# Expert order taken from a table: two prefetched experts, then those of several blocks, then the rest

## The diff under test

The table on the chip gets a second ordering. An expert's place in it is computed on VectorE: experts 0 and 1 come first (their weights are prefetched), then all experts with more than one block, in the order of their numbers, then the others. The constant `settled` is 0 for experts 0 and 1, and 1 for the others. The table of blocks now names the expert through this order, its first block follows from the places, and a new part (`ORDER_AT`) names the expert at each place, from which SyncE takes the address of each load. The table's matmul carries four rows of 64 where it carried two, and VectorE copies them out. The blocks' own work is unchanged. A few scratch areas move.

```diff
--- before.py
+++ after.py
@@ -84,10 +84,13 @@
 MAX_BLOCKS = 64
 
 
+ORDER_AT = MAX_BLOCKS + 2 + NEXP
+
+
 CONST_WIDTHS = [("ident", 128), ("causal", 128), ("blockcausal", 64),
                 ("cos", 3 * 32), ("sin", 3 * 32), ("decay", 3 * 16), ("chunk_decay", 16),
                 ("window", 256), ("cache_mask", 128), ("new_mask", 8 * 64),
-                ("iota", 64), ("before", 128), ("ones", 128), ("k_batch", 4), ("row", 1), ("stack", 32)]
+                ("iota", 64), ("before", 128), ("ones", 128), ("k_batch", 4), ("row", 1), ("stack", 32), ("settled", 32)]
 FIRST_CONSTS = 128
 EARLY_COLS = 16 + KD
 CONST_AT = {}
@@ -170,7 +173,7 @@
     stat = sb("stat", [P, 96])
     ARENA = 5888
     arena = sb("arena", [P, ARENA])
-    table_i = sb("table_i", [1, MAX_BLOCKS + 2 + NEXP], I32)
+    table_i = sb("table_i", [1, ORDER_AT + NEXP], I32)
     top_i = sb("top_i", [P, 3, 8], U32)
     ps = ctx.enter_context(nc.psum_tensor("ps", [P, 8, HALF], FP32))
 
@@ -243,9 +246,15 @@
     slot_of = cut(448, 3, NEXP)
     rtmp = cut(544, 3, NEXP)
     slot_base = cut(640, MAX_BLOCKS)
-    of_block = cut(704, 2)
+    of_block = cut(704, 4)
     n_of = cut(768, NEXP)
     cum_of = cut(800, NEXP)
+    several = cut(4832, 2, NEXP)
+    cum_several = cut(4896, 2, NEXP)
+    rest_before = cut(4960, NEXP)
+    ends = cut(5024, 2, NEXP)
+    sources = cut(5088, 2, NEXP)
+    chosen = cut(5152, 2, 2, NEXP)
     sel_now = cut(1408, 2, 3)
     gate_now = cut(1416, 3)
     gate_last = cut(1424, 3)
@@ -264,14 +273,14 @@
 
     b1_parts = consts[:, FIRST_CONSTS:FIRST_CONSTS + D].bitcast(BF16)
     bias_rows, bias_rest = [cut(0, D), cut(D, D), cut(0, D)], cut(3 * D, D)
-    passed = cut(4736, 2, NEXP)
+    passed = cut(4768, 2, NEXP)
     hot = cut(3456, 3, TOPK * NEXP)
     hot_gate = cut(3968, 3, TOPK * NEXP)
     top = cut(4480, 3, 8)
     top_at = cut(4512, 3, 8)
     top_gate = cut(4544, 3, TOPK)
     top_sum = cut(4560, 3)
-    table_rows = cut(4608, 2, MAX_BLOCKS)
+    table_rows = cut(1536, 4, MAX_BLOCKS)
 
     after_router = xT[:, :, :].rearrange("p k t -> p (k t)")
     y_parts = after_router[:, 0:3 * HALF // 2].bitcast(BF16).rearrange("p (n c) -> p n c", n=3)
@@ -456,19 +465,26 @@
         def blocks_before(e):
             return sp.value_load(table_i[0:1, bass.ds(MAX_BLOCKS + 1 + e, 1)], min_val=1, max_val=MAX_BLOCKS)
 
+        def expert_at(place):
+            return sp.value_load(table_i[0:1, bass.ds(ORDER_AT + place, 1)], min_val=0, max_val=NEXP - 1)
+
         with sp.Fori(0, NEXP // 4 - 1) as g:
             for u in range(4 * EXPERT_UNITS):
                 if u % EXPERT_UNITS == 0:
                     blocks = blocks_before(4 * g + (u // EXPERT_UNITS + 1))
                 e, j = divmod(u + SLOTS, EXPERT_UNITS)
+                if j == 0 or u == 0:
+                    expert = expert_at(4 * g + e)
                 sp.wait_ge(unit_used, EXPERT_UNITS * blocks + u % EXPERT_UNITS)
-                sp.dma_start(ring[:, u % SLOTS, :], ins["w_moe"][bass.ds(4 * g + e, 1), j, :, :].rearrange("a p n -> p (a n)")).then_inc(unit_in[u % SLOTS], 16)
+                sp.dma_start(ring[:, u % SLOTS, :], ins["w_moe"][bass.ds(expert, 1), j, :, :].rearrange("a p n -> p (a n)")).then_inc(unit_in[u % SLOTS], 16)
         for u in range(4 * EXPERT_UNITS - SLOTS):
             if u % EXPERT_UNITS == 0:
                 blocks = blocks_before(NEXP - 4 + u // EXPERT_UNITS + 1)
             e, j = divmod(u + SLOTS, EXPERT_UNITS)
+            if j == 0 or u == 0:
+                expert = expert_at(NEXP - 4 + e)
             sp.wait_ge(unit_used, EXPERT_UNITS * blocks + u % EXPERT_UNITS)
-            sp.dma_start(ring[:, u % SLOTS, :], ins["w_moe"][NEXP - 4 + e, j, :, :]).then_inc(unit_in[u % SLOTS], 16)
+            sp.dma_start(ring[:, u % SLOTS, :], ins["w_moe"][bass.ds(expert, 1), j, :, :].rearrange("a p n -> p (a n)")).then_inc(unit_in[u % SLOTS], 16)
         for t in range(2):
             sp.wait_ge(final_ready, t + 1)
             sp.dma_start(outs["y_prompt"][t * P:(t + 1) * P, :], R[:, t, :]).then_inc(stored, 16)
@@ -1364,25 +1380,43 @@
             done(X.scalar_tensor_tensor(out=n_of, in0=counted, scalar=float(BLOCK * m), in1=n_of, op0=ALU.is_gt, op1=ALU.add))
         done(X.tensor_tensor_scan(out=cum_of, data0=ones[:, 0:NEXP], data1=n_of, initial=0.0, op0=ALU.mult, op1=ALU.add))
 
-        done(X.tensor_scalar(passed[:, 0, :], cum_of, const("row"), None, ALU.is_le))
-        done(X.tensor_tensor(passed[:, 1, :], passed[:, 0, :], n_of, ALU.mult))
-        done(X.tensor_reduce(of_block, passed, AX.X, ALU.add))
-        done(X.tensor_scalar(of_block[:, 0:1], of_block[:, 0:1], float(NEXP - 1), None, ALU.min))
+        done(X.tensor_tensor(several[:, 1, :], n_of, const("settled"), ALU.is_gt))
+        done(X.tensor_tensor(several[:, 0, :], several[:, 1, :], n_of, ALU.mult))
+        for a in range(2):
+            done(X.tensor_tensor_scan(out=cum_several[:, a, :], data0=ones[:, 0:NEXP], data1=several[:, a, :], initial=0.0, op0=ALU.mult, op1=ALU.add))
+        done(X.tensor_tensor(rest_before, cum_of, cum_several[:, 0, :], ALU.subtract))
+        both_rows = [P, 2, NEXP]
+        totals = cum_several[:, :, NEXP - 1:NEXP].to_broadcast(both_rows)
+        rest_rows = rest_before.unsqueeze(1).to_broadcast(both_rows)
+        done(X.tensor_tensor(ends, totals, rest_rows, ALU.add))
+        done(X.tensor_tensor(cum_several, cum_several, ends, ALU.subtract))
+        done(X.tensor_tensor(cum_several, cum_several, several[:, 1:2, :].to_broadcast(both_rows), ALU.mult))
+        done(X.tensor_tensor(ends, ends, cum_several, ALU.add))
+        done(X.tensor_copy(sources[:, 0, :], iota[:, 0:NEXP]))
+        done(X.tensor_tensor(sources[:, 1, :], ends[:, 0, :], n_of, ALU.subtract))
+
+        done(X.tensor_scalar(passed[:, 1, :], sources[:, 1, :], const("row"), None, ALU.is_le))
+        done(X.scalar_tensor_tensor(out=passed[:, 0, :], in0=ends[:, 0, :], scalar=const("row"), in1=passed[:, 1, :], op0=ALU.is_gt, op1=ALU.mult))
+        done(X.tensor_scalar(passed[:, 1, :], ends[:, 1, :], const("row"), 1.0, ALU.subtract, ALU.is_equal))
+        chosen_rows = [P, 2, 2, NEXP]
+        done(X.tensor_tensor(chosen, passed.unsqueeze(2).to_broadcast(chosen_rows), sources.unsqueeze(1).to_broadcast(chosen_rows), ALU.mult))
+        done(X.tensor_reduce(of_block, chosen.rearrange("p a b e -> p (a b) e"), AX.X, ALU.add))
         done(X.tensor_scalar(of_block[:, 1:2], of_block[:, 1:2], const("row"), -float(BLOCK), ALU.subtract, ALU.mult))
 
-        done(X.tensor_tensor(table_rows, ident[:, 0:MAX_BLOCKS].unsqueeze(1).to_broadcast([P, 2, MAX_BLOCKS]),
-                             of_block.unsqueeze(2).to_broadcast([P, 2, MAX_BLOCKS]), ALU.mult), diag_ready)
+        done(X.tensor_tensor(table_rows, ident[:, 0:MAX_BLOCKS].unsqueeze(1).to_broadcast([P, 4, MAX_BLOCKS]),
+                             of_block.unsqueeze(2).to_broadcast([P, 4, MAX_BLOCKS]), ALU.mult), diag_ready)
 
         pick_slots()
 
         aux_filled(dve, "table")
-        table = aux_bank("table")[:, 0:2 * MAX_BLOCKS].rearrange("p (a g) -> p a g", a=2)
+        table = aux_bank("table")[:, 0:4 * MAX_BLOCKS].rearrange("p (a g) -> p a g", a=4)
         done(X.tensor_copy(slot_base, table[:, 1, :]))
-        X.tensor_copy(table_i[0:1, 0:MAX_BLOCKS], table[0:1, 0, :]).then_inc(used("table"), 1)
+        done(X.tensor_copy(table_i[0:1, 0:MAX_BLOCKS], table[0:1, 0, :]))
+        done(X.tensor_copy(table_i[0:1, ORDER_AT:ORDER_AT + NEXP], table[0:1, 2, 0:NEXP]))
+        X.tensor_copy(table_i[0:1, MAX_BLOCKS + 1:MAX_BLOCKS + 1 + NEXP], table[0:1, 3, 0:NEXP]).then_inc(used("table"), 1)
         aux_taken(dve, "table")
         done(X.tensor_copy(table_i[0:1, MAX_BLOCKS:MAX_BLOCKS + 1], cum_of[0:1, NEXP - 1:NEXP]))
-        done(X.tensor_copy(table_i[0:1, MAX_BLOCKS + 1 + NEXP:], cum_of[0:1, NEXP - 1:NEXP]))
-        done(X.tensor_tensor(table_i[0:1, MAX_BLOCKS + 1:MAX_BLOCKS + 1 + NEXP], cum_of[0:1, :], n_of[0:1, :], ALU.subtract), table_ready)
+        done(X.tensor_copy(table_i[0:1, MAX_BLOCKS + 1 + NEXP:ORDER_AT], cum_of[0:1, NEXP - 1:NEXP]), table_ready)
 
         dve.wait_ge(top_exp, 1)
         done(X.tensor_reduce(top_sum, top_gate, AX.X, ALU.add))
@@ -1917,7 +1951,7 @@
         gather_first()
         pe.wait_ge(diag_ready, 1)
         aux_free("table")
-        mm(aux_bank("table")[:, 0:2 * MAX_BLOCKS], ones[0:MAX_BLOCKS, :], table_rows[0:MAX_BLOCKS].rearrange("p a g -> p (a g)"),
+        mm(aux_bank("table")[:, 0:4 * MAX_BLOCKS], ones[0:MAX_BLOCKS, :], table_rows[0:MAX_BLOCKS].rearrange("p a g -> p (a g)"),
            start=True, stop=True).then_inc(aux_ready, 1)
         for name in ("lg2", "pos", "table"):
             aux_taken(pe, name)
@@ -2024,6 +2058,7 @@
     c["ones"][:] = 1
     c["row"][:, 0] = p
     c["stack"][:] = p[:, None] % NEXP == np.arange(NEXP)
+    c["settled"][:, 2:] = 1
     c["k_batch"][:64] = q[:, None] // STEPS % 4 == np.arange(4)[None, :]
```

## The program it belongs to

```python
def moe(x, router_w, router_b, w1, b1, w2, b2):
    T, D = x.shape
    logits = (x @ router_w).astype(jnp.float32) + router_b.astype(jnp.float32)
    top_v, top_i = lax.top_k(logits, TOP_K)
    gates = jax.nn.softmax(top_v, axis=-1)
...
    def expert_block(args):
        xblk, e = args
        hdn = xblk @ w1[e] + b1[e]
        g, up = hdn[:, :D_FF], hdn[:, D_FF:]
        g = jnp.minimum(g, SWIGLU_LIMIT)
        up = jnp.clip(up, -SWIGLU_LIMIT, SWIGLU_LIMIT)
        act = (up + 1.0) * (g * jax.nn.sigmoid(g * SWIGLU_ALPHA))
        return act @ w2[e] + b2[e]
...
    y = jnp.zeros((T + 1, D), yb.dtype).at[tok_buf].add(yb * gate_buf[:, None].astype(yb.dtype))
    return y[:T]
```

## Baseline

| | |
|---|---|
| time, median of 3 (lowest, highest) | 1535.88 us (1534.1, 1538.94) |
| span of the profiled execution | 1536.4 us |
| first expert matmul | 574.6 us after the span's start |
| blocks of the expert loop / experts | 34 / 32 |
| expert units loaded | 192 of 2 MB |
| issue to landing of an expert unit, least / median / most | 7.6 / 21.7 / 35.3 us |
| a [128x384] tensor operation of `pick_slots` (L1349) | 0.56 us |
| busy: TensorE / VectorE / ScalarE / GpSimd | 95% / 43% / 22% / 9% |
| the chain that ended last, by engine | TensorE 85%, DMA 9%, VectorE 3% |

### One profiled run, no edit

The page is one execution under the profiler, slowest core; times in us unless marked ns, Lnnn a source line. Parts: engine busy times, 40 slices in busy tenths (PEclk is TensorE's granted clock), DMA queues, the critical chain, the costliest instruction groups (busy, mean ns, idle before and its releaser), DMA issues.

```text
span 1536.4 us, 21087 instructions
## 1 busy us (share of the span) xinstructions
PE 1459.3 (95%) x8212; PEld 615.6 (40%) x8213; DVE 660.2 (43%) x1004; ACT 338.7 (22%) x610; POOL 135.0 (9%) x127
## 2 busy tenths in 40 slices
PE   5989899999999969999999999999999999999996
PEld 3456455455555543333333333333333333333332
DVE  1232123663257483443534434434435344354444
ACT  2124332212223241121121211211211212112121
POOL 0000000313238530000000000000000000000000
PEclk9999999999999969999999999999999999999999
DMA  9754542461334959999999999999885999999994
GB/s 375 232 230 157 198 166 89 143 184 62 124 99 158 320 231 411 427 427 429 429 427 428 429 430 429 427 429 429 374 357 233 428 430 428 428 427 430 429 428 195
DMA packets 40606, 495.74 MB, mean 323 GB/s; under 512 B 5461, under 2 KB 6005, under 8 KB 11765
## 3 DMA queue, kind: packets, MB, share of 16 engines
q1 hardware_dynamic: 35700, 480.18, 75.6%
q0 software_dynamic: 4864, 14.98, 3.4%
HBM read 490.41 MB, written 4.73 MB: 322 GB/s over the span
## 4 chain that ended last, share of the span: by engine, by line
PE 85%; DMA 9%; DVE 3%; ACT 2%; issue 1%; POOL 1%; SPq 0%; DVEq 0%; ACTq 0%
PE ps L1952 27%; PE ps L1503 18%; PE ps L1977 15%; DMA memory<-in_w_moe 7%; PE ps L1506 5%; PE ps L1898 5%; PE ps L1883 4%; PE ps L1465 4%; DMA memory<-in_w_dense 2%; PE ps L1481 1%; PE ps L1959 1%; PE ps L1614 1%; PE ps L1641 1%; PE ps L1942 1%; POOL memory L571 1%
## 5 line engine op out<-in xcount | busy, mean ns | idle before, releaser
L1952 PE MATMUL ps<-memory,arena 128*64 128x512 f32 x2176 | 483.3, 596 | 16.0 <-DMA memory<-in_w_moe 8.3
L1503 PE MATMUL ps<-memory,xT 128*128 128x512 f32 x672 | 303.5, 607 | 5.3 <-DMA memory<-in_w_dense 3.4
L1952 PEld LDWEIGHTS ps<-memory,arena 128*64 128x64 f32 x2176 | 152.5, 137 | 307.2 <-issue 285.7
L1977 PE MATMUL ps<-memory,arena 128*64 128x512 f32 x1088 | 248.5, 598 | 0.1
L1503 PEld LDWEIGHTS ps<-memory,xT 128*128 128x128 f32 x672 | 127.4, 194 | 158.3 <-issue 151.6
L1977 PEld LDWEIGHTS ps<-memory,arena 128*64 128x64 f32 x1088 | 72.7, 136 | 146.1 <-issue 138.9
L1441 DVE TENSOR_TENSOR R<-R,xT 128x1024 f32<-128x1024 f32 (+1 forms) x102 | 124.7, 1222 | 3.5
L1430 DVE TENSOR_SCALAR arena<-ps 128x512 f32<-128x512 f32 x34 | 23.5, 692 | 232.1 <-PE ps L1959 232.1
L1438 DVE SCALAR_TENSOR_TENSOR xT<-ps,arena,mod 128x1024 f32<-128x1024 f32 x68 | 87.1, 1281 | 8.8 <-PE ps L1898 8.8
L1898 PE MATMUL ps<-xT,arena 64*128 64x512 bf16 x630 | 85.9, 379 | 2.9 <-DVE xT L1447 2.9
L883 ACT ACTIVATE xT<-ps 128x512 f32<-128x512 f32 x35 | 21.0, 599 | 306.2 <-PE ps L1883 302.0
(11 more groups left out here) (305 smaller groups left out, 1180.1 us busy)
## 6 DMA issues: line engine op xcount, KB each, us to landing
memory<-in_w_moe SPq DMA_DIRECT2D x192, 2048.0 KB, 21.7
memory<-in_w_dense SPq DMA_DIRECT2D x33, 2048.0 KB, 9.1
memory<-in_state POOLq DMA_DIRECT2D x8, 256.0 KB, 7.7
out_sample_retention<-memory POOLq DMA_DIRECT2D x8, 256.0 KB, 5.1
memory<-mod_rows SPq DMA_DIRECT2D x4, 512.0 KB, 9.8
arena<-in_b POOLq DMA_DIRECT2D x9, 128.0 KB, 2.7
R<-in_x_prompt SPq DMA_DIRECT2D x1, 1024.0 KB, 10.4
arena<-in_cache_kT POOLq DMA_DIRECT2D x8, 128.0 KB, 4.4
```

Source lines behind the costliest of these rows:

```text
L1503: last = mm(banks[t][0], xT[:, k, t * P:t * P + P], wv[:, k, :], start=(k == 0), stop=(k == KD - 1), skip_group_check=True)
L1952: last = mm(ps[64 * a:64 * a + 64, half, :], xgT[:, k, j % 2, :], wv[:, k, HALF * a:HALF * a + HALF], start=(j % 2 == 0 and k == 0), stop= ...
L1977: last = mm(ps[64 * a:64 * a + 64, 2, :], actT[:, k, j - 4, :], wv[:, k, HALF * a:HALF * a + HALF], start=False, stop=(j == 5 and k == 3), ...
```

## Measured

Change in run time: +1.4%.

| | before | after |
|---|---|---|
| median | 1537.16 us (4 runs) | 1557.68 us (4 runs, 1553.1 to 1563.14) |
| span of the profiled execution | 1536.4 us | 1551.3 us |
| TensorE waiting for expert weights (table of waits) | 8.3 us, 11 times | 22.3 us, 28 times |
| issue to landing of an expert unit, median | 21.7 us | 30.9 us |
| DMA's share of the chain that ended last | 9% | 21% |

The changed kernel is slower: ratio 1.0142, 95% interval 1.0118 to 1.0166, or about 22 us (the two medians lie 20.5 us apart).

A forecast was written before the change was run, and what follows sets the result against it. The prediction took the weight loads, 29.4 us per one-block expert against TensorE's 27.5 us, to bound the expert stage after the early double experts. It summed 1535.9 + 15.6 + 1 = 1552.5 us, range 1547 to 1558.

The forecast's parts named there:

- The mechanism: Expert stage: early second blocks meet a hardly drained ring, most of their up to 27.5 us is lost, and loads limit.
- the end of the stage: Expert stage's end: last weight unit lands at 1533.4 us instead of last matmuls beginning at 1517.84; end moves by 15.6 us.
- the setup: Ahead of the expert stage: thirteen small VectorE operations, 3 us, mostly absorbed by a slow product of 6.59 us; 1 us remains.
- the two terms of the sum: Added to the old time: 15.6 us at the expert stage's end and 1 us from the work ahead of it.
- The strongest case for the other side: Expert stage: loads keep pace after the early second blocks, 10.7 us of waits vanish, 1 us setup added: 1526 us.

## Afterwards

### Why the prediction was right in its direction and too low in its size

**Main cause.** The kernel became slower because the two experts that have two blocks of tokens were taken third and fourth, where the ring of eight weight slots was still nearly full; before, they were at places 17 and 19, counted from 0. With that order alone put into the old kernel, by renumbering its experts, it took 1.0104 times as long (about 16 us), and the stretch from the second block to the last weight unit grew from 914.2 to 933.0 us, as it did in the changed kernel (933.4). With the same two experts at places 10 and 21 the stretch took 903.5 us, TensorE never waited for weights, and the kernel ran at 0.9934 of the old time.

**The mechanism, which was predicted.** TensorE needs 27.5 us for a block; the loads need 29.4 us for an expert's six units of 2 MB, at 428 GB/s. An expert of one block eats 1.9 us of the lead that the ring holds, a second block gives back at most what is missing. The forecast said that this gift would be wasted at places 2 and 3, and that the loads would then limit the stage. The changed kernel's trace shows the loads at 54 GB/s from 686 to 712 us, and TensorE's waits for weights growing from 8.3 us in 11 waits to 22.3 us in 28. The Trainium skill (DMA: Bandwidth & Descriptors, Where 436 GB/s comes from) puts the ceiling of the 16 ports into SBUF at 435 GB/s; the trace agrees as far as 428 GB/s goes. The same section says that the memory side, at about 358 GB/s, binds transfers from HBM to SBUF; in this case, with one core at work, it doesn't: 428 GB/s were held over 411 us.

**Step that failed: the end of the stage.** The forecast computed when the last weight unit would land and let the last matmuls begin there, which gave +15.6 us. The landing was right: the trace's transfers end by about 1529 us, 820 us after the last full ring at 709.35, where 819.7 was computed. The rate of all transfers was 389 GB/s from 1524 to 1528 us and 0 from 1529 on. But the last matmuls began at 1532.71. TensorE waited for a unit last at 1519.64, the fourth of the expert's six:

```profile
1519.64 3.65 PE ps L1986 x16
...
1524.48 1.97 PE ps L1917 x16
...
1527.78 3.59 PE ps L2011 x16
...
1532.71 3.61 PE ps L2011 x16
```

From there its own work takes 1532.71 - 1519.64 = 13.1 us to the sixth unit (the fourth unit, the next block's gather, transposes, scatters, the fifth unit), and the two further loads only 9.8. So the fifth and sixth unit are not waited for (the table of waits has no such wait in the whole stage), and the wait that limits the end is that for the fourth. This step cost 13.1 - 9.8 = 3.3 us, and the stage grew by 19.3 us in the trace, not 15.6; the other 0.4 us were not followed further.

**Step that failed: the setup.** "Setup" is the stretch from the last projection matmuls to the second block. The forecast added thirteen small VectorE operations, 3 us, let a slow product of VectorE behind them absorb 2 of these, and put 1 us into the sum. The product did shrink, from 6.59 to 0.56 us, and the first block's matmuls began no later: 38.0 us after the last projection group, 37.9 before. What was overlooked lies behind it. From the counts to the finished table VectorE took 563.74 - 547.26 = 16.5 us where it had taken 563.43 - 554.38 = 9.1. More than half of the 7.4 us is time beside GpSimd: three of the table's operations, of a kind that takes about 0.2 us elsewhere, took 2.0 us each while GpSimd's worked. In the old kernel it was the product, at 565.54 us and behind the finished table, that stood beside GpSimd's work. In the changed one it ran when that was over:

```profile
564.39 0.56 DVE L1425 TENSOR_TENSOR arena<-arena 128x384 f32<-128x384 f32 x1
```

So what the product gave back the table had already lost. On the table hang TensorE's turn of the first gathered tokens, ScalarE's copy of it, ScalarE's middle parts of the tokens, GpSimd's last parts, and only then SyncE's load of the last prefetched unit and of the gate rows. GpSimd finished 44.6 us after the last projection group, where it was 37.4. VectorE needed the gate rows for the first block:

```profile
DVE arena L1454 <- DMA memory<-mod_rows: 18.1, 1, 18.1
```

That wait was 10.2 us before. The first block took 599.29 - 567.14 = 32.2 us instead of 29.1, and setup grew by 3.2 us, not 1. The prediction asked how much of the added work the next operation of the same engine absorbs; it should have followed every engine that waits for the table. No run kept GpSimd's work away from the table's, so how the 2.2 us that were missed divide between the added operations and GpSimd is not shown.

**Cost of the table when the order is left as it was.** With the old order in the changed kernel the time was 1.0042 of the old one: 1.9 us of setup, and 4.1 us in the stage, where the late prefetch left the ring about 4 us less lead. In the changed kernel this second part hardly shows: with the early double experts the stage took 933.0 us in the old kernel and 933.4 with the longer table. That fits the early double experts filling the ring again, as the 54 GB/s from 686 to 712 us say; that the late prefetch was the cause of the 4.1 us is argued from its 6.3 us of delay, not shown by a run of its own.

**Sums.** Forecast 15.6 + 1 = 16.6 us; traces 19.3 + 3.2 = 22.5 us; measured ratio 1.0142, 21.8 us. The forecast of 1552.5 us is below the median of 1557.7, which stands at the upper edge of the range of 1547 to 1558; the ratio of 1.0142 on the old kernel's median of 1537.2 gives 1559.0, just outside it. The mechanism was right; the two terms of the sum were too small, by 3.7 and 2.2 us.

**The strongest case for the other side** was 1526 us, if the loads kept pace behind the early double experts. They didn't. That the number lies near the 1527.6 us of the old kernel with the double experts spread is no merit of that case: both take away the same waits.

### What to carry to other kernels

Where loads through a ring run a little slower than the work on them, an item with extra work per byte repays only lead that has been used up, at most as much as is missing. Place such items where the ring has been drained, one at a time, and not together right behind a prefetch. When a forecast ends on the last load, look for the wait that really binds in the last item; and when work is added to a table that several engines wait for, follow each of them to its next load.

### What the runs showed of the hardware

Some of VectorE's short operations became ten times longer beside GpSimd's. The timelines of the changed kernel, VectorE and then GpSimd:

```profile
552.86 0.23 DVE L1394 TENSOR_TENSOR arena<-arena 128x64 f32<-128x64 f32 x1
553.12 1.98 DVE L1395 COPY arena<-consts 128x32 f32<-128x32 f32 x1
555.14 2.05 DVE L1396 TENSOR_TENSOR arena<-arena 128x32 f32<-128x32 f32 x1
557.22 2.03 DVE L1398 TENSOR_SCALAR arena<-arena,consts 128x32 f32<-128x32 f32 x1
559.29 0.25 DVE L1399 SCALAR_TENSOR_TENSOR arena<-arena,consts 128x32 f32<-128x32 f32 x1
```

```profile
552.90 6.31 POOL L665 TENSOR_TENSOR memory<-memory,W 128x1024 f32<-128x1024 f32 x3 [3.02 <-PE ps L1905]
```

Three operations of 32 columns took 2.0 us each exactly while three GpSimd operations of 2.1 us each ran; the one that began 0.04 us before GpSimd took 0.23 us, the one behind them 0.25. The Trainium skill (SBUF — State Buffer, SBUF: two separate sides) says that GpSimd and those VectorE operations that run in a 2-port mode or have two inputs in SBUF share a pair of ports as an exclusive lock, which the one that starts first holds for its whole instruction. The trace agrees in the length of the delays, one GpSimd operation for each of VectorE's. With the old order in the changed kernel two other operations took 2.19 and 2.15 us (the first is shown to begin 0.03 us before GpSimd's, so the order of two so close starts can't be read off), and a reduction of 128 columns in the midst of GpSimd's work took 0.29 us: not every operation is held up. Each trace shows a different set, as the start of GpSimd's work against the table's moves.
